# Layer-0 modulation summed on VectorE inside the mixer, and a rebuilt entry to the experts: a four-branch mixer, mixture of experts and adaLN block on one core

## The chip, the cores and the metric

The kernel runs on one core of a Trainium2 chip. The metric is the device time of one launch in microseconds; the time before is 2012.97 us, the median of 3 runs.

## The reference, cut to what matters

For one sequence of 256 tokens and 1024 columns, all in float32:

```python
def forward(x, c):
    x = layer_norm(alpha * x + mixer(x), ln1)
    x = layer_norm(alpha * x + moe(x), ln2)
    for i in range(2):
        mod = silu(c) @ ada_w[i] + ada_b[i]   # nine chunks of 1024: shift, scale and gate of each sublayer
        x = x + 0.5 * gate0 * rmsnorm(ffn(modulate(rmsnorm(x), shift0, scale0)))
        x = x + gate1 * rmsnorm(attention_i(modulate(rmsnorm(x), shift1, scale1)))   # sparse, then differential
        x = x + 0.5 * gate2 * rmsnorm(ffn(modulate(rmsnorm(x), shift2, scale2)))
    return x
```

The mixer projects x, and computes a linear recurrence (a), a gated delta rule (b), stick-breaking attention (c) and gated linear attention (d). Their results, each times w_branch and a sigmoid gate of x, are added and multiplied by w_out. The mixture has 16 experts in 4 groups: each token takes the group whose two best scores sum highest, and in it the two best experts, of 512 columns each. The modulation is, for each of two layers, a product of one vector with a matrix of 1024 x 9216; this change concerns the first 5 x 1024 columns of layer 0, which the first sublayers after the experts need.

## The kernel before, in words

Every engine runs its own list of instructions in order, and semaphores tie the lists together. Matmuls with high precision are made of products of high and low parts (x_hi, x_lo, w_hi, w_lo): ScalarE takes the high part, VectorE the low one. A ring of 1 MB slots holds the weights; SP issues their loads in order, each as the slot's last user is done.

The mixer is laid out by one list, `STEPS`, which all engines go through; each engine runs those steps for which it has a function (`pe_steps`, `act_steps`, `dve_steps`), so the list sets the order of work on every engine. After the projections (until 179 us) come 32 `merge` steps (one for each branch and 128 output columns: 12 matmuls into a bank, a tanh on ScalarE, one or two VectorE products), laid between the steps of branch c (`c_z`, `c_cum`, `c_out` for four pairs of heads, each a chain that goes back and forth among TensorE, ScalarE and VectorE), branch d (`d_gate`, `d_attn`, `d_intra`, 16 `d_chunk`) and branch b (`b_kk` to `b_end`). Some merges are cut into four parts (`merge_part`).

```python
STEPS += [("d_gate",), ("b_pre",)] + [("ada", n) for n in range(2)]
STEPS += [_MERGE[8]] + [("ada", n) for n in range(2, EARLY_ADA)] + [_MERGE[9], ("d_attn",), _MERGE[10], ("d_intra",)]
for c in range(16):
    STEPS += [("d_chunk", c), ("merge_part", 11 + c // 4, c % 4)]
```

`p_ada` multiplies one 1 MB unit of the modulation's matrix with the condition column, as one-column stationary matmuls of 512 columns. Four of the 20 units run in the mixer (the lines above), the rest at the entry, where `fill_ada` puts them between the entry's own steps on TensorE. `ada_drain` copies the sums out on ScalarE and `store_quad` stores them from POOL's queue.

The last eight merges (`split_merge`, from merge 24, the tail) have their gates in split precision, two banks in turn. Then `square_out` multiplies by w_out, tile of 128 tokens by tile, tells `mixer_out` once for each tile, and the entry follows: `row_stats` and `row_scale` (the norm of a tile), `turn_tile` (transposes on TensorE), `take_xT` (scale and shift by column, half of the columns on VectorE and half on ScalarE), the router's 32 matmuls over both tiles (`find_slots`), `route` on VectorE (group scores, the best group, the sort of the tokens by group into 5 tiles, the two best experts), and the gathers (`gather_part`: the sorted rows as matmuls with a permutation, high and low parts apart). The 5 tiles' groups go to `tile_group`, which SP reads before it issues the first expert weights.

In the differential sublayer (`v_differential`, `a_differential`) the heads are rotated (`apply_rope`) after lambda's exponential has come back from ScalarE, and TensorE turns the rotated heads (`turn_heads`, step "roped") before the attention scores.

## Time and profile before

| | us |
|---|---|
| median of 3 runs (2012.7 to 2013.3) | 2012.97 |
| the profiled execution | 2022.09 |
| its span | 2020.4 |
| projections / merges and branches / tail and w_out | 0 to 179 / 179 to 447 / 447 to 510.8 |
| the experts' entry / the experts | 503 to 548 / 548 to 928 |
| four ffn, a sparse and a differential sublayer | 928 to the end |

The profile is of one execution. Times in its rows are microseconds from the span's start. PE is TensorE's matmuls, DVE is VectorE, ACT ScalarE, POOL GpSimd, SP SyncE; PEclk is the granted TensorE clock as a share of full speed. "L2349" is a line of the kernel; where a helper records an operation, its line is the helper's and the tile's name tells what it is. In brackets behind an instruction stands the time for which its engine had idled and what ended it.

### The profile page before, as it was taken

The page shows a single profiled execution, that of the slowest core. Times are in us where ns is not written, and L with a number is a line of the kernel's source. Part 1 is how long each engine was busy: PE and PEld are TensorE (multiplying, and loading weights), DVE is VectorE, ACT ScalarE, POOL GpSimd, SP SyncE. Part 2 cuts the span into 40 slices and gives each one's busy share as a digit, 9 for nine tenths or more (in the row PEclk, how much of TensorE's full clock was granted, in tenths as well). Part 3 has the DMA queues.
Part 4 walks back from the last instruction along what each step waited for, and adds up shares of the span by engine and source line. Part 5 has one row for each costly group of instructions (what it writes and reads, how often), then busy time and mean ns, then how long its engine had stood idle before and what let it go on. Part 6 is the DMA issues. An engine that isn't in the chain of part 4 may idle for free.

```text
span 2020.4 us, 30004 instructions
## 1 busy us (share of the span) xinstructions
PE 1907.1 (94%) x11911; PEld 1638.2 (81%) x11911; DVE 1402.4 (69%) x1912; ACT 977.2 (48%) x1392; POOL 80.7 (4%) x173
## 2 busy tenths in 40 slices
PE   8999999989899999997999987999999999789998
PEld 7988787869488888876999873799989999648997
DVE  3873453636789889797787784587869876646755
ACT  4664401224477777774433545433454445464333
POOL 7000000000000000000000000000000000000000
PEclk9999999989899999997999988999999999899999
DMA  8543432116989999994888630499669957226653
GB/s 247 162 147 126 146 105 84 42 44 249 377 313 355 333 324 355 350 348 161 298 305 292 207 128 21 167 333 326 216 228 325 324 197 242 77 88 210 229 187 105
DMA packets 218567, 442.97 MB, mean 219 GB/s; under 512 B 12940, under 2 KB 163750, under 8 KB 201040
## 3 DMA queue, kind: packets, MB, share of 16 engines
q1 hardware_dynamic: 211888, 424.70, 60.9%
q0 software_dynamic: 6560, 16.63, 2.5%
q8 instruction: 81, 1.33, 0.3%
q14 instruction: 38, 0.31, 0.0%
HBM read 440.16 MB, written 1.14 MB: 218 GB/s over the span
## 4 chain that ended last, share of the span: by engine, by line
PE 66%; DVE 7%; ACT 5%; DMA 2%; issue 1%; SPq 0%; DVEq 0%; ACTq 0%
PE P L810 65%; ACT merged L1772 1%; DVE w_lo L2396 1%; DVE h L2349 1%; ACT w_hi L1806 1%; DVE xs L2349 1%; DMA ring<-in_w_up 1%; DMA ring<-in_ffn_w_up 1%; ACT sparse_slot L1772 1%; ACT proj L1772 1%; ACT st L1772 1%; DVE w_lo L2838 0%; PE P L1431 0%; DVE merged L2342 0%; DMA ring<-in_w_gate 0%
## 5 line engine op out<-in xcount | busy, mean ns | idle before, releaser
L810 PE MATMUL P<-x_parts,w_hi 128*128 128x256 f32 x2496 | 448.4, 282 | 2.7 <-DVE w_lo L2396 2.7
L2396 DVE TENSOR_TENSOR w_lo<-ring,w_hi 128x1024 fp32r<-128x1024 f32 x302 | 352.5, 1220 | 79.4 <-ACT w_hi L1806 78.8
L810 PEld LDWEIGHTS P<-x_parts,w_hi 128*128 128x128 f32 x2496 | 386.2, 188 | 14.2 <-issue 5.2
L810 PE MATMUL P<-w_hi,x_parts 128*128 128x256 f32 (+2 forms) x1504 | 372.6, 334 | 8.6 <-DVE w_lo L2838 4.4
L810 PE MATMUL P<-x_parts,w_lo 128*128 128x256 f32 x1248 | 350.4, 281 | 0.0
L1806 ACT ACTIVATE w_hi<-ring 128x1024 fp32r<-128x1024 f32 x302 | 299.3, 1051 | 99.6 <-DMA ring<-in_ffn_w_down 65.7
L2838 DVE TENSOR_TENSOR w_lo<-ring,w_hi 128x1024 fp32r<-128x1024 f32 x240 | 280.7, 1221 | 32.1 <-ACT w_hi L2045 29.5
L810 PEld LDWEIGHTS P<-w_hi,x_parts 128*128 128x128 f32 x1504 | 256.9, 190 | 43.9 <-issue 12.3
L2045 ACT ACTIVATE w_hi<-ring 128x1024 fp32r<-128x1024 f32 x240 | 240.7, 1052 | 90.1 <-DMA ring<-in_w_up 32.9
L810 PEld LDWEIGHTS P<-x_parts,w_lo 128*128 128x128 f32 x1248 | 235.1, 188 | 0.0
L810 PE MATMUL P<-w_lo,x_parts 128*128 128x256 f32 (+2 forms) x752 | 232.4, 331 | 0.0
L810 PE MATMUL P<-w_hi,hid_hi 128*128 128x512 f32 x512 | 202.5, 396 | 1.4 <-DVE hid_lo L2342 1.4
L810 PE MATMUL P<-w_hi,hid_lo 128*128 128x512 f32 x512 | 202.4, 395 | 0.0
L810 PE MATMUL P<-w_lo,hid_hi 128*128 128x512 f32 x512 | 202.3, 395 | 0.0
L2031 ACT ACTIVATE silu<-P 128x256 f32<-128x256 f32 (+1 forms) x88 | 33.7, 383 | 296.3 <-PE P L810 274.0
L810 PEld LDWEIGHTS P<-w_lo,x_parts 128*128 128x128 f32 x752 | 143.5, 191 | 13.5
L810 PEld LDWEIGHTS P<-w_hi,hid_lo 128*128 128x128 f32 x512 | 96.0, 187 | 23.5
L810 PEld LDWEIGHTS P<-w_hi,hid_hi 128*128 128x128 f32 x512 | 96.2, 188 | 21.5 <-DVE hid_lo L2342 1.6
L810 PE MATMUL P<-xT,ring 128*128 128x256 f32 x448 | 109.7, 396 | 2.6 <-DMA ring<-in_w_in 2.0
L810 PEld LDWEIGHTS P<-w_lo,hid_hi 128*128 128x128 f32 x512 | 96.0, 188 | 19.9
L810 PE MATMUL P<-xm_hi,w_lo 128*128 128x256 f32 x352 | 101.6, 289 | 0.0
L2808 DVE TENSOR_TENSOR hid<-silu,P 128x256 f32<-128x256 f32 (+1 forms) x80 | 33.5, 419 | 97.7 <-ACT silu L2031 97.6
...
## 6 DMA issues: line engine op xcount, KB each, us to landing
...
```

The costliest lines, as they stand in the source:

```text
L810: return pe.matmul(o, l, r, start=start, stop=stop, **kw)
L1772: a.done(act.activation(o, i, fn, **kw), name)
L1806: act.activation(w_hi[:, slot, c:c + half], ring[:, slot, c:c + half], ACT.Copy).then_inc(sem("w_hi"), 1)
L2031: act.activation(silu[p, k % 2, :], P[p, k % 2, 0:S], ACT.Silu).then_inc(sem("silu"), 1)
L2045: act.activation(w_hi[:, n % R, c:c + UNIT // 2], ring[:, n % R, c:c + UNIT // 2], ACT.Copy).then_inc(sem("w_hi"), 1)
L2349: v.done(dve.scalar_tensor_tensor(out=o, in0=x, scalar=s, in1=y, op0=op0, op1=op1), name)
L2396: dve.tensor_tensor(w_lo[:, slot, c:c + half], ring[:, slot, c:c + half], w_hi[:, slot, c:c + half].bitcast(F32), ALU.subtract).then_inc(s ...
L2808: dve.tensor_tensor(x, silu[done:128, k % 2, :], up, ALU.mult).then_inc(sem("hid_part"), 1)
L2838: dve.tensor_tensor(w_lo[:, n % R, c:c + UNIT // 2], ring[:, n % R, c:c + UNIT // 2], w_hi[:, n % R, c:c + UNIT // 2].bitcast(F32), ALU.su ...
```

## The change

What it does:

- Layer-0 modulation. The 20 units of 1 MB leave SP's ring and TensorE's matmuls. The matrix comes as 40 strips of 128 x 1024 (0.5 MB) through POOL's queue into two buffers. VectorE multiplies each strip by its condition column and adds it to one 128 x 1024 sum (`v_strip`); after each eight strips TensorE sums over the partitions with a column of ones (`p_strip_sum`, four matmuls), ScalarE copies the row out (`strips_out`) and POOL stores it. `STRIPS_BEHIND` says behind which step of `STEPS` how many strips go, `STRIP_SUMS` where the five sums go.
- Tail. Gates 0, 2, 3 and 1 of the last branch run ahead of the wait for branch b (`tail_merge`), over six banks; the split halves move in the list.
- Entry. The norm's sums are taken as each bank of w_out ends (`mixer_out` is told four times), the copy of the variance goes, the transposed columns of tile 0 are taken by ScalarE, the router runs tile by tile; tile 0's scale and shift are done by POOL, tile 1's by VectorE; group scores take 5 operations in place of 11, scans are joined; the first four tiles have fixed groups, so only the fifth tile's group is read by SP; high and low parts of the rows are taken tile by tile, and the ada fillers are gone.
- Differential sublayer. Lambda's exponential goes ahead of the values' copy, the rotation ahead of lambda and the gains, the next scores behind the transposes.

```diff
-STEPS += [("d_gate",), ("b_pre",)] + [("ada", n) for n in range(2)]
-STEPS += [_MERGE[8]] + [("ada", n) for n in range(2, EARLY_ADA)] + [_MERGE[9], ("d_attn",), _MERGE[10], ("d_intra",)]
+STEPS += [("d_gate",), ("b_pre",), _MERGE[8], _MERGE[9], ("d_attn",), _MERGE[10], ("d_intra",)]
...
-_put(("b_o", 3), [("tail_lo", 0), ("tail_lo", 1)])
-STEPS += [("y_parts",), _MERGE[23], ("tail_lo", 2), _MERGE[24], ("tail_hi", 3), ("tail_lo", 3), _MERGE[25], ("tail_hi", 4),
-          ("out_parts", 0), ("tail_lo", 4), _MERGE[26], ("out_parts", 1), _MERGE[27], ("tail_hi", 5), ("out_parts", 2), ("tail_lo", 5), _MERGE[28],
+_put(("b_o", 3), [("tail_lo", 0), ("tail_lo", 1), ("tail_lo", 2)])
+STEPS += [("y_parts",), _MERGE[23], ("tail_hi", 3), ("tail_lo", 3), _MERGE[24], ("tail_hi", 4), _MERGE[25], ("tail_lo", 4),
+          ("out_parts", 0), _MERGE[26], ("out_parts", 1), ("tail_hi", 5), _MERGE[27], ("out_parts", 2), ("tail_lo", 5), _MERGE[28],
...
+STRIPS_BEHIND = [(_MERGE[1], 1), (_MERGE[2], 3), (("c_out", 0), 1), (_MERGE[3], 1), (_MERGE[4], 2), (_MERGE[6], 1), (("c_out", 2), 2),
+                 (_MERGE[7], 2), (("c_out", 3), 2), (("b_pre",), 1), (_MERGE[9], 1)]
+STRIPS_BEHIND += [(("merge_part", 11 + c // 4, c % 4), 1) for c in range(16) if c != 7]
+STRIPS_BEHIND += [(("merge_part", 15, 1), 1), (_MERGE[16], 1), (_MERGE[17], 1), (STATE_PARTS[1], 1), (STATE_PARTS[3], 2), (STATE_PARTS[5], 1), (STATE_PARTS[8], 1)]
+STRIP_SUMS = _MERGE[5], _MERGE[8], ("merge_part", 12, 3), ("merge_part", 15, 0), STATE_PARTS[9]
+_k = 0
+for _step, _count in STRIPS_BEHIND:
+    _put(_step, [("strip", k) for k in range(_k, _k + _count)])
+    _k += _count
+for c, _step in enumerate(STRIP_SUMS):
+    _put(_step, [("strip_sum", c)])
...
+TAIL_BANKS = 0, 1, 4, 5, 2, 3, 0, 1
...
+        strip_sum = rowbc[:, 2, :]
+        strip_in = rowbc[:, 3, :], yT[1][:, :, :].rearrange("p a b -> p (a b)")
...
+                k, e = divmod(run, IN_GROUP)
+                if k == GROUPS and not last_group:
+                    sp.wait_ge(sem("tile_group"), 1)
+                    last_group.append(sp.value_load(tile_group[0:1, 0:1], min_val=0, max_val=GROUPS - 1))
+                g = k if k < GROUPS else last_group[0]
                 w = A[name][0].rearrange("(g e) (p t) n -> g e p (t n)", e=IN_GROUP, p=128)
-                return w[bass.ds(g, 1), e, :, half * UNIT:half * UNIT + UNIT].rearrange("o p n -> (o p) n")
+                one = slice(g, g + 1) if k < GROUPS else bass.ds(g, 1)
+                return w[one, e, :, half * UNIT:half * UNIT + UNIT].rearrange("o p n -> (o p) n")
...
-                if n == moe:
-                    sp.wait_ge(sem("tile_group"), 1)
-                    group = [sp.value_load(tile_group[0:1, t:t + 1], min_val=0, max_val=GROUPS - 1) for t in range(TILES)]
...
+            def load_strip(k):
+                if k >= 2:
+                    pool.wait_ge(sem("strip_used"), k - 1)
+                load(strip_in[k % 2], strip_source(A, k), "strip_here%d" % (k % 2))
+            def store_strips(c):
+                pool.wait_ge(sem("ada_out"), c + 1)
+                pool.dma_start(mod_raw[c * D:c * D + D].rearrange("(j n) -> j n", n=256), ada_row[0:128:32, 0:256]).then_inc(sem("ada_stored"), 16)
+            pool.wait_ge(sem("proj_out"), 2 * len(PROJ))
+            for k in range(STRIPS + 2):
+                if k < STRIPS:
+                    load_strip(k)
+                if k >= 9 and k % 8 == 1:
+                    store_strips(k // 8 - 1)
...
+            pool.wait_ge(sem("turnable"), 1)
+            pool.wait_ge(sem("xt_psum1"), 3)
+            g.done(pool.tensor_tensor(xs[:, 0, :], xs[:, 0, :], rowbc[:, 2, :], ALU.mult))
+            g.done(pool.tensor_tensor(xs[:, 0, :], xs[:, 0, :], rowbc[:, 3, :], ALU.add))
+            g.mark("first_rows")
...
+                if parts:
+                    for c in range(2):
+                        part(3, last[1], 0, 0, (c,))
+                        t.tell(part(3, last[1], 1, 0, (c,)), name)
+                else:
+                    t.tell(x, name)
...
+            def tail_merge(d):
+                if d >= 6:
+                    pe.wait_ge(sem("merged"), TAIL + d - 5)
                 if d == 0:
+                    pe.wait_ge(sem("merged"), TAIL - 1)
+                    for ahead in (0, 2):
+                        split_gate(ahead)
+                    pe.wait_ge(sem("ada_out"), ADA_CHUNKS)
+                    split_gate(3)
                     pe.wait_ge(sem("merged"), TAIL)
-                    split_gate(1 - bank, 1, g)
-                w = tail_weights(w, 512)
-                if d == 0:
+                    split_gate(1)
                     t.see("xm")
+                elif d >= 4:
+                    split_gate(d)
+                w = tail_weights(marks["tail"][TAIL_BRANCH_UNIT[d // 4]], 512)
                 for c in range(4):
-                    x = mm3(P[:, bank, S:2 * S], [part[:, c, (d % 4) * 128:(d % 4) * 128 + 128] for part in w],
+                    x = mm3(P[:, TAIL_BANKS[d], S:2 * S], [part[:, c, (d % 4) * 128:(d % 4) * 128 + 128] for part in w],
...
+            def p_strip_sum(c):
+                pe.wait_ge(sem("strip_used"), 8 * c + 8)
+                if c:
+                    pe.wait_ge(sem("ada_out"), c)
+                for j in range(4):
+                    x = mm(P[32 * j:32 * j + 1, STRIP_BANKS[c], 0:256], ones[:, 0:1], strip_sum[:, 256 * j:256 * j + 256])
                 t.tell(x, "ada_used")
...
+                    if i:
+                        turn_tile(1, "turnable")
+                        t.see("xt_dve")
+                    t.see("xt_act")
                     for d in range(DT):
-                        x = mm(P[:, 3, 16 * i:16 * i + 16], xT[:, d, i * 128:i * 128 + 128], wr[:, d, :],
+                        x = mm(P[:, 1, 16 * i:16 * i + 16], xT[:, d, i * 128:i * 128 + 128], wr[:, d, :],
                                start=d == 0, stop=d == DT - 1)
                 t.tell(x, "route_psum")
-                fill_ada(3)
                 t.see("sorting")
...
             def experts():
-                turn_tile(1, "turnable")
-                fill_ada(1)
-                x_taken()
                 find_slots()
-                fill_ada(3)
                 t.see("sorting")
                 pe.wait_ge(sem("rows_hi"), 2)
                 for q, bank in enumerate((7, 6, 2, 3)):
                     gather_part(0, q, bank, 0, rows_hi)
-                fill_ada(2)
                 t.see("sorting")
                 for q, bank in enumerate((7, 6, 2, 3)):
                     t.tell(gather_part(0, q, bank, 1, rows_lo), "x_sorted")
-                fill_ada(ADA_UNITS - late_ada[0])
...
-                        scores(n + 2)
-                    if n + 2 < len(units):
                         values(n + 2)
                     if n == 7:
                         pe.wait_ge(sem("s_read"), 8)
...
                             x = pe.transpose(P[:, 2, (2 * k + j) * 128:(2 * k + j) * 128 + 128],
                                              pr_d[:, k, j * 128:j * 128 + 128], ident[:, :])
                     t.tell(x, "pt")
+                    if n + 2 < len(units):
+                        scores(n + 2)
...
+                table(ACT.Sqrt)
+                row_deviation(0, 2)
+                a.see("xt_psum1")
+                normed_columns(0, range(4))
+                row_deviation(1, 2)
+                normed_columns(0, range(4, 8))
                 table(ACT.Sigmoid)
-                take_xT("ln1")
+                a.see("xt_psum1")
+                normed_columns(1, range(4, 8))
+                act.wait_ge(sem("first_rows"), 1)
+                rows_high(0)
                 a.see("route_psum")
-                f(sc[:, :], P[:, 3, 0:32], ACT.Sigmoid, "sc")
-                a.see("first_rows")
-                for i in range(2):
-                    f(rows_hi[:, i, :, :], xs[:, i, :].rearrange("p (f c) -> p c f", c=DT), ACT.Copy, "rows_hi")
-                ada_drain(EARLY)
+                f(sc[:, :], P[:, 1, 0:32], ACT.Sigmoid, "sc")
+                act.wait_ge(sem("first_rows"), 2)
+                rows_high(1)
...
-                values_out(0)
                 a.see("lam_in")
                 f(st[:, 56:58], st[:, 56:58], ACT.Exp, "lam_exp")
+                values_out(0)
...
+            def v_strip(k):
+                half, c, d = k % 2, k // 8, k % 8
+                if k == 0:
+                    v.see("cond")
+                if d == 0 and c:
+                    dve.wait_ge(sem("ada_used"), c)
+                dve.wait_ge(sem("strip_here%d" % half), (16 * 15 if half else 0) + 16 * (k // 2 + 1))
+                column = cols[:, V_C + d:V_C + d + 1]
+                if d == 0:
+                    ts(strip_sum, strip_in[half], column)
+                else:
+                    stt(strip_sum, strip_in[half], column, strip_sum, ALU.mult, ALU.add)
+                v.mark("strip_used")
...
-                first_pair = True
-                for x in range(4):
-                    for y in range(x + 1, 4):
-                        tt((gs if first_pair else pair).unsqueeze(2), b4[:, :, x:x + 1], b4[:, :, y:y + 1], ALU.add)
-                        if not first_pair:
-                            tt(gs, gs, pair, ALU.max)
-                        first_pair = False
+                gs, both = s(1)[:, 0:8], s(2)[:, 0:16].rearrange("p (g k) -> p g k", k=2)
+                top = s(2)[:, 16:32].rearrange("p (g k) -> p g k", k=2)
+                pairs = s(0).rearrange("p (g k e) -> p g k e", k=2, e=2)
+                tt(both, pairs[:, :, :, 0], pairs[:, :, :, 1], ALU.add)
+                tt(top, pairs[:, :, :, 0], pairs[:, :, :, 1], ALU.max)
+                tt(gs, top[:, :, 0], top[:, :, 1], ALU.add)
+                tt(both[:, :, 0], both[:, :, 0], both[:, :, 1], ALU.max)
+                tt(gs, gs, both[:, :, 0], ALU.max)
...
+                v.see("rows_hi")
+                rows_low(0)
                 v.see("sort_psum")
-                n, c, ends, base = (srt[:, 4 * x:4 * x + 4] for x in range(4))
-                held, slot = srt[:, 16:24].rearrange("p (i g) -> p i g", i=2), srt[:, 24:26]
-                copy(n, P[:, 2, 8:12])
-                ts(c, n, 0.0, None, ALU.is_gt)
-                stt(c, n, 128.0, c, ALU.is_gt, ALU.add)
-                v.done(dve.tensor_tensor_scan(ends, ones[:, 0:4], c, 0.0, ALU.mult, ALU.add))
-                past = srt[:, 28:28 + 4 * TILES].rearrange("p (k g) -> p k g", g=4)
-                tt(past, along(slot_no[:, 0:TILES], 4), over(ends, TILES), ALU.is_ge)
-                v.done(dve.tensor_reduce(srt[:, 48:48 + TILES], past, AX.X, ALU.add))
-                ts(srt[:, 48:48 + TILES], srt[:, 48:48 + TILES], float(GROUPS - 1), None, ALU.min)
-                copy(tile_group[:, 0:TILES], srt[:, 48:48 + TILES], "tile_group")
-                tt(base, ends, c, ALU.subtract)
-                ts(base, base, 128.0, -1.0, ALU.mult, ALU.add)
-                tt(held, P[:, 2, 0:8].rearrange("p (i g) -> p i g", i=2), over(base, 2), ALU.add)
-                tt(held, held, s(4)[:, 0:8].rearrange("p (i g) -> p i g", i=2), ALU.mult)
-                v.done(dve.tensor_reduce(slot, held, AX.X, ALU.add))
+                tt(held, P[:, 2, 0:8].rearrange("p (i g) -> p i g", i=2), hot, ALU.mult)
+                v.done(dve.tensor_reduce(rank, held, AX.X, ALU.add))
+                stt(past, rank, 128.0, past, ALU.is_gt, ALU.mult)
+                tt(slot, rank, first_of, ALU.add)
+                tt(slot, slot, past, ALU.add)
+                n = srt[:, 0:4]
+                ts(n, P[:, 2, 8:12], 128.0, None, ALU.is_gt)
                 for i in range(2):
                     ts(to_slot[:, i, :], slot_no[:, :], slot[:, i:i + 1], None, ALU.is_equal, name="sorting" if i else None)
-                v.see("rows_hi", 2)
-                for i in range(2):
-                    tt(rows_lo[:, i, :, :], xs[:, i, :].rearrange("p (f c) -> p c f", c=DT), rows_hi[:, i, :, :].bitcast(F32), ALU.subtract,
-                       "sorting" if i else None)
+                v.see("rows_hi")
+                rows_low(1)
+                low_at(expert_at["w_gate", 0, 0])
+                tt(n, n, slot_no[:, 0:4], ALU.mult)
+                v.done(dve.tensor_reduce(srt[:, 4:5], n, AX.X, ALU.add))
+                copy(tile_group[:, 0:1], srt[:, 4:5], "tile_group")
...
+                for i in range(2):
+                    dve.wait_ge(sem("proj_out"), proj_before[0] + 15 + i)
+                    apply_rope(i, D + 512, 8)
+                    v.mark("roped")
                 v.see("lam_exp")
...
+                for c in range(2):
+                    v.see("mixer_out")
+                    if i and c:
+                        v.mark("unit_used")
+                    q = slice(c * 512, c * 512 + 512)
+                    stt(xs[:, i, q], xs[:, i, q], 2 * DN_ALPHA, P[:, 4 + 2 * i + c, :], ALU.mult, ALU.add)
+                    v.done(dve.bn_stats(st[:, 20 + 6 * c:26 + 6 * c], xs[:, i, q]))
+                row_moments(i)
```

## Rows read from the trace of the kernel before

**Rows 1.** Engine totals on the page: busy us, share of the span, instructions.
```profile
PE 1907.1 (94%) x11911; PEld 1638.2 (81%) x11911; DVE 1402.4 (69%) x1912; ACT 977.2 (48%) x1392; POOL 80.7 (4%) x173
```

**Rows 2.** Table of stretches: us, busy time by engine, granted clock, DMA share, GB/s.
```profile
179.00:230.00 51.00, 51.00 (x260) 41.82 (x259) 19.03 (x24) 23.21 (x30) 0.00 (x0) 1.00 0.31 103
...
260.00:320.00 60.00, 60.00 (x376) 51.11 (x375) 27.35 (x68) 4.16 (x7) 0.00 (x0) 1.00 0.33 106
...
450.00:453.00 3.00, 0.27 (x1) 0.27 (x2) 2.36 (x4) 0.74 (x2) 1.69 (x4) 0.77 0.69 156
453.00:458.00 5.00, 5.00 (x24) 5.00 (x25) 2.07 (x2) 0.00 (x0) 0.00 (x0) 0.50 1.02 355
...
522.00:530.00 8.00, 8.00 (x42) 4.37 (x42) 4.73 (x20) 4.05 (x3) 0.00 (x0) 0.50 1.01 424
...
544.00:548.00 4.00, 0.00 (x0) 0.00 (x0) 2.82 (x5) 2.94 (x3) 0.00 (x0) 0.90 1.02 426
...
560.00:920.00 360.00, 357.28 (x1631) 289.94 (x1630) 318.00 (x307) 263.08 (x293) 3.70 (x7) 1.00 0.95 340
...
1733.00:1738.00 5.00, 4.25 (x24) 3.63 (x22) 4.67 (x9) 1.70 (x3) 0.00 (x0) 0.50 0.00 0
```

**Rows 3.** What SP's queue waited for in 560 to 920: total us, times, longest.
```profile
SPq L616 <- PE P L810: 300.4, 112, 5.1
```

**Rows 4.** Operations on one tile (mod_w): ns min/median/max, first and last start.
```profile
L2828 DVE SCALAR_TENSOR_TENSOR merged<-mod_w,cols,merged x52: 1273/1280/1285, 989.5 to 1890.0; 128x1024 f32<-128x1024 f32 x52
```

**Rows 5.** Groups of TensorE's instructions, whole span: busy us, mean ns, idle before.
```profile
L810 PE MATMUL P<-ring,cols 128*1 128x512 f32 x160 | 24.2, 651 | 0.0
...
L810 PE MATMUL P<-merged,ones 128*1 128x256 f32 x104 | 8.0, 377 | 0.8 <-DVE merged L2831 0.8
```

**Rows 6.** DMA issues of the whole span: count, KB each, median us to landing.
```profile
rowbc<-in_post_norm POOLq DMA_DIRECT2D x6, 512.0 KB, 5.8
```

**Rows 7.** DMA issues in the quiet stretch 945 to 955, same columns.
```profile
rowbc<-in_post_norm POOLq DMA_DIRECT2D x1, 512.0 KB, 3.7
```

**Rows 8.** Timeline of branch c, 196 to 214: start us, us, engine line op.
```profile
200.20 0.96 DVE L2349 SCALAR_TENSOR_TENSOR c_e<-c_zs 128x768 f32<-128x768 f32 x1 [1.67 <-ACT c_zs L1772]
...
209.66 0.84 ACT L1772 ACTIVATE c_w<-c_w 128x768 f32<-128x768 f32 x1
...
211.39 0.88 PE L810 MATMUL P<-c_w,sb_v 128*64 128x256 f32 x8
```

**Rows 9.** Timeline of branch d, 232 to 258.
```profile
234.69 0.91 DVE L2536 MEMSET d_reset<- 128x1024 f32 x1 [0.28 <-DVE merged L2349]
...
236.00 3.60 PE L810 MATMUL P<-ring,cols 128*1 128x512 f32 x16
...
255.52 1.23 DVE L2342 TENSOR_TENSOR rowbc<-tri,small 128x1024 f32<-128x1024 f32 x1
...
255.54 2.05 PE L810 MATMUL P<-gl_q,gl_k 128*128 128x128 f32 x16 [1.64 <-DVE gl_k L2342]
```

**Rows 10.** Timeline of the experts' entry, 503 to 549.
```profile
510.79 4.47 PE L810 MATMUL P<-ring,cols 128*1 128x512 f32 x40
...
519.32 6.46 PE L810 MATMUL P<-wr,xT 128*128 128x16 f32 x32 [1.58 <-DVE xT L2345]
...
525.88 0.20 ACT L1772 ACTIVATE sc<-P 128x32 f32<-128x32 f32 x1 [6.66 <-PE P L810]
...
535.81 2.00 PE L810 MATMUL P<-to_slot,rows_hi 128*128 128x128 f32 x16 [1.28 <-DVE to_slot L2346]
...
548.30 0.77 PE L810 MATMUL P<-w_hi,x_parts 128*128 128x512 f32 x1 [4.42 <-DVE w_lo L2838]
```

**Rows 11.** Timeline of the differential sublayer, 1716 to 1740.
```profile
1732.41 1.97 PE L1566 MATMUL P<-ident,proj 128*128 128x128 f32 x8 [7.67 <-DVEq L268]
```

**Rows 12.** What TensorE waited for in branch b, 320 to 450.
```profile
PE P L810 <- DVE b_vn L2342: 2.3, 1, 2.3
```

**Rows 13.** Groups of POOL's instructions, whole span: busy us, mean ns, idle before.
```profile
L763 POOL MEMSET merged<- 128x1024 f32 x4 | 3.8, 953 | 49.0 <-PE P L810 49.0
```

274 lines of the change are left out of this document (113 added, 161 removed).

## Prediction

> **What bounds the kernel now.** I read the engine totals first: TensorE is busy 94% of the span, VectorE 69% [rows 1]. The table of stretches [rows 2] then shows where that average breaks. In the mixer's merges TensorE is busy 51.00 of 51.00 us (179 to 230) and 60.00 of 60.00 (260 to 320), and VectorE only 19.03 and 27.35. In the experts (560 to 920) TensorE has 357.28 of 360.00, and SP, which issues the weight loads, spent 300.4 us there waiting for TensorE to free a buffer [rows 3]. So weights are not late in that stretch, and whatever the experts' entry saves or loses moves the end by the same amount. The soft places are the gaps in TensorE's order: 450 to 453, the entry (503 to 548), and 1724.7 to 1732.4 in the differential sublayer. After two of them the granted clock is 0.50, the lower level of 1.2 GHz [rows 2]. The change touches all three gaps, and it puts new VectorE work into the stage that has none.
>
> The sum is made against the profiled execution (2022.09 us, span 2020.4), which is 9.1 us over the median of 2012.97; I apply the difference to the median. A measurement of this kernel tells some 0.2% (4 us) from no change.
>
> **Mixer: 40 strips.** Removed: 160 one-column matmuls, 24.2 us of TensorE [rows 5]. Only two groups of 3.6 us lie among the merges (the first at 236.00 [rows 9]); the rest fill holes at the entry. SP loses 20 loads of 1 MB. Added: 40 VectorE operations on 128x1024. The nearest row, the same multiply-add in later layers, is 1.28 us [rows 4], so 51 us in all. Added too: five sums on TensorE (eight such matmuls cost 8.0/13 = 0.6 us [rows 5]; four are needed, I take 0.6), five small ScalarE copies, and 40 loads of 512 KB on POOL's queue. There are two buffers, so load k is issued when strip k-2 is done. A load of that size landed 3.7 us after issue where the queue had little else [rows 7], 5.8 us as a median of six others beside busier queues [rows 6]. The mixer's DMA share is 0.31 to 0.33 [rows 2], so I take 3.7, and 3.8 with the semaphore. The ends are no wait at all and 5.8.
>
> I replayed the four engines' orders from merge 0 to the end of branch d with the rows' durations. Without the change this gives c_out(1), c_out(3) and d_attn on TensorE at 211.1, 232.9 and 255.1; the trace has 211.39, 233.28 and 255.54. With the change:
> - Branch c. Strips 1 to 3 stand on VectorE ahead of c_e of head pair 2, strip 4 too. Strip 0 ends at 198.1, load 2 then lands at 202.0, load 3 at 203.7, load 4 at 207.2, strip 4 ends at 208.5. So c_e starts at 208.5 instead of 200.20 [rows 8]. In before the exponential that c_out(1) needs ended at 210.5 and c_out(1) began at 211.39 [rows 8]: 0.9 us of slack. The later chain is unchanged, so c_out(1) starts at 218.8 (+7.7). Strips 5 to 7 and 8 to 10 add 3.7 and 2.7 in the same manner: c_out(3) at 247.0, +14.1.
> - Branch d. Strips 11 to 14 stand ahead of d's first VectorE step, which moves from 234.69 to 255.6 (+21). From there the VectorE and ScalarE chain takes the same 20.8 us (234.69 to 255.5 [rows 9]); b_pre's 2.5 and strip 15's 1.3 follow on VectorE. TensorE meanwhile had merge 8, the two ada groups and merge 9 in before, and waited 1.64 us [rows 9]. Now the second sum stands between merge 8 and merge 9 in TensorE's order and waits for strip 15, which is behind b_pre. So TensorE stands from 255 to 280, then runs the sum and merge 9 partly at the lower clock (5.2 becomes 7.3 us, as after the gap in 450 to 453 [rows 2]), and d_attn starts at 288.4: +33.3.
> - Chunks of d. With 15 strips VectorE's 27.35 of 60.00 [rows 2] becomes some 47, still below TensorE, one strip in each chunk's idle time. The sums and chunks where a merge's product also falls add 2. Branch d ends at **+35** us.
> With loads that are never late it is +25, with 5.8 us loads +47. POOL waits for VectorE at each load; behind it on POOL stand only the stores of the sums and the loads of the layer norm's rows and of x, first needed at the entry: free, unless the last strip is late by tens of us.
> Strips 32 to 39 lie in branch b, where VectorE is the last to arrive in four of TensorE's waits, the longest 2.3 us [rows 12]. Eight strips of 1.28 on the path would be 10; most fall into ScalarE's turns: +2 (0 to +5).
>
> **Tail: -6 (-7 to -3).** Four gate products come ahead of the wait for branch b's end; 24 matmuls took 5.0 us at the lower clock [rows 2], so each product is some 2.5 at the higher and the four cover the gap. The 3 us gap (TensorE busy 0.27 of 3.00) and what the next 5.0 us lose to the clock [rows 2] go: 2.7 + 2.5, and a little of the hi/lo order. What is late next is at most the split halves on VectorE, at 2.36 of 3.
>
> **Entry: -12 (-17 to -7).** In before w_out ends at 510.8; then come a norm over two banks, the router over both tiles (6.46 us at the lower clock), route, sort, the two gathers and the first gate at 548.30 [rows 10], after 4.42 us in which the weights were late, because they wait for the sorted groups and the DMA share is 1.0 up to there [rows 2]. With the change the chain from 510.6 is: second tile's last bank 0.66 + 0.71, moments to scale 2.1, transposes 1.1 to 2, columns 2.4, router of the second tile alone 1.6 to 3.2, scores 0.4, route 2.9 (six small VectorE operations of 0.2 and one scan less than 4.3), counts 1.3 to 2, short sort and to_slot 2.5 to 3.5, two gathers of 2.0, x_parts 2.5: about 22 to 27 us with releases, the first gate at 532 to 538. Weights for four static tiles are there: slots of w_out free from 490 on, and 20 MB of ada units no longer pass through the ring. TensorE is idle more without its fillers, so I take the half-clock end, 536. Tile 0's scale and shift move to POOL, two two-input operations that start after its transposes, near 509.5. On ScalarE the high parts of these rows (2.1 us) now stand ahead of the scores, which are due near 520, so POOL has until 518: cover of 4.2 us for each. No row shows POOL at this; its nearest, a 128x1024 fill, is 0.95 [rows 13], and VectorE's like product is 1.25. I take them as hidden; at 8 us each the scores would come 7.6 us late.
> The Trainium skill ("GPSIMD Engine Reference", 3.1 Elementwise) has 4497 ns for a two-input operation of 2048 elements, so an estimate of 2.25 us here, and the sum would stay as it is.
>
> **Differential: -8 (-11 to -6).** TensorE waits 7.67 us for the rotated heads [rows 11] behind the lambda exponential, two 1.23 us products and smaller steps, and runs at 0.50 after it [rows 2]. The rotation now goes ahead: ready at 1724 instead of 1732.3. The gap goes, the clock stays up. Scores placed behind the transposes: 0 (plus or minus 2), since the softmax chain on VectorE and ScalarE bounds that loop.
>
> Sum: 35 + 2 - 6 - 12 - 8 = **+11**: 2024 us. Ends: 25 + 0 - 7 - 17 - 11 = -10 and 47 + 5 - 3 - 7 - 6 = +36.
>
> **Rivals.**
> 1. *The strips are hidden* (chance 0.12, the other side). VectorE idles 32 of 51 us in branch c; if its strips run in those holes, the mixer costs nothing and 26 us are gained: 1987. For it: the idle share. Against: the idle time is the latency of one chain with 0.9 us of slack, VectorE runs in order, and the second sum stands where it stands. It decides at c_out(1): starting before 213, and d_attn before 260.
> 2. *Loads are never late* (0.14). The order alone costs +25; with the entry between -17 and -12, 25 + 1 - 6 - 17 - 8 = -5 (2008), or 2012. For it: the light DMA load. Against: 3.7 us of landing.
> 3. *POOL's loads are slow* (0.13): 5.8 us each, mixer +47, total +23: 2036. For it: six such loads had that median [rows 6].
> The Trainium skill ("SBUF — State Buffer", two separate sides) says that a DMA issued from GpSimd can be held while VectorE runs a two-port mode, as the descriptors can't be written then; it speaks for this rival, and no row of mine tells how often that would hit here.
> 4. *POOL holds the scores* (0.08). If its two products take 8 us each, the entry gains 12 - 7.6 = 4 and the total is +19: 2032. For it: an unseen price, and everything behind the scores waits. Against: the cover.
> The forecast has 0.53.
>
> **How the numbers follow.** Faster: rival 1 and most of rival 2 (0.12 + 0.12) = 0.24. Same: the rest of rival 2 and the lower edge of the forecast (0.06), 0.08. Slower: 0.47 + 0.13 + 0.08 = 0.68. The range 2001 to 2040 leaves out rival 1 (0.12) and the outer edges of the others. The forecast's own range is 2013 to 2032.
>
> **What would show it.** In the changed profile: strips of 1.28 us on VectorE; a wait of some 7 us before c_out(1) and one of over 20 us before the second sum; branch d ending at 362; no gap at the tail; w_out's end at 542 (510.8 + 35 + 2 - 6), the first gate near 567 (+31 - 12), and everything after it later by 19 until the differential sublayer gives 8 back. A TensorE that is busy all through 179 to 290 would prove me wrong.

## The result, and the profile after

The changed kernel is slower. Its median is 2045.28 us (four runs, 2042.09 to 2047.76) against 2013.13 for the kernel before beside it (four runs, 2012.7 to 2018.5): a ratio of 1.0153, 95% interval 1.013 to 1.0176, or +32 us. That is above the range on record. The profiled execution took 2044.03 us (span 2042.3).

The engine totals of the changed kernel's page, which answer [rows 1], say little: 17 us of matmuls are gone, 46 us of VectorE's work are new.

```profile
PE 1889.9 (93%) x11791; PEld 1635.9 (80%) x11791; DVE 1448.0 (71%) x1939; ACT 980.8 (48%) x1402; POOL 108.3 (5%) x220
```

A ledger says more. It compares, between the two profiled executions, the first or last start of one group of TensorE's instructions at the end of each stage; "here" is what the stage adds, "forecast" the prediction's term for it.

| up to | before | after | shift | here | forecast |
|---|---|---|---|---|---|
| d_attn | 255.5 | 296.8 | +41.3 | +41.3 | +33.3 |
| branch b's first product | 326.9 | 369.8 | +42.9 | +1.6 | +2 |
| tail's first merge | 446.5 | 493.4 | +46.9 | +4.0 | +2 |
| w_out, first product | 487.1 | 527.9 | +40.8 | -6.1 | -6 |
| w_out, last product | 510.5 | 549.5 | +39.0 | -1.8 | 0 |
| first gate of the experts | 548.3 | 582.0 | +33.7 | -5.3 | -12 |
| end of the sparse sublayer | 1279.4 | 1306.9 | +27.5 | -6.2 | 0 |
| first attention score of the differential one | 1735.1 | 1754.4 | +19.3 | -8.2 | -8 |
| last score | 1772.4 | 1794.3 | +21.9 | +2.6 | 0 |
| the end | 2003.4 | 2025.3 | +21.9 | 0 | |

So 21.9 us lie between the two profiles; the medians lie 32 apart, as before's profiled execution stood 9 us over its median and after's 1 us under. The changed execution had reached the first `c_out` 1.4 us sooner (196.08 against 197.43), ahead of anything that the change edits, so the mixer's own cost up to d_attn is 42.6.

The mixer, from the timeline of the changed kernel (start us, us, engine, line, operation, and in brackets the idle time before it and what ended it). `rowbc<-yT,cols,rowbc` and `rowbc<-rowbc,cols` are the strips.

```profile
199.21 0.53 POOL L641 DMA_DIRECT2D yT<-in_ada_w  x1 [1.37 <-DVEq L273]
...
207.50 1.28 DVE L2370 SCALAR_TENSOR_TENSOR rowbc<-rowbc,cols 128x1024 f32<-128x1024 f32 x1 [2.33 <-DMA rowbc<-in_ada_w]
...
208.94 0.96 DVE L2370 SCALAR_TENSOR_TENSOR c_e<-c_zs 128x768 f32<-128x768 f32 x1 [0.15 <-DVE rowbc L2370]
...
219.31 1.55 PE L829 MATMUL P<-c_w,sb_v 128*64 128x256 f32 x8 [9.19 <-ACT c_w L1793]
...
221.91 0.53 POOL L641 DMA_DIRECT2D yT<-in_ada_w  x1 [12.24 <-DVEq L273]
...
228.17 1.28 DVE L2370 SCALAR_TENSOR_TENSOR rowbc<-yT,cols,rowbc 128x1024 f32<-128x1024 f32 x1 [4.71 <-DMA yT<-in_ada_w]
...
254.13 0.53 POOL L641 DMA_DIRECT2D yT<-in_ada_w  x1 [4.89 <-DVEq L273]
...
260.34 1.28 DVE L2370 SCALAR_TENSOR_TENSOR rowbc<-yT,cols,rowbc 128x1024 f32<-128x1024 f32 x1 [5.11 <-DMA yT<-in_ada_w]
...
263.98 0.91 DVE L2550 MEMSET d_reset<- 128x1024 f32 x1 [0.39 <-DVE rowbc L2370]
...
287.01 1.28 DVE L2370 SCALAR_TENSOR_TENSOR rowbc<-yT,cols,rowbc 128x1024 f32<-128x1024 f32 x1
...
288.41 1.03 PE L829 MATMUL P<-rowbc,ones 128*1 128x256 f32 x8 [28.70 <-DVEq L273]
...
289.37 5.88 PE L829 MATMUL P<-xT,ring 128*128 128x256 f32 x16
...
296.81 1.95 PE L829 MATMUL P<-gl_q,gl_k 128*128 128x128 f32 x16
```

The strips of 1.28 us stand on VectorE ahead of c_e, which starts at 208.94 where before had 200.20 [rows 8]. TensorE then waits 9.19 us for c_w, and `c_out(1)` starts at 219.31 in place of 211.39. Branch d's first VectorE step starts at 263.98 instead of 234.69 [rows 9]. The second sum waits 28.70 us for strip 15 at 287.01, behind both of b_pre's products, and merge 9 behind it takes 5.88 us. In 190 to 300 TensorE waited 28.7 us for the sum and 12.8 for c_w in three waits; in 179 to 260 before had 2.2 in all.

The table of stretches (columns as in [rows 2]) shows branch c with holes, the long wait, merge 9 partly at the lower of the clock's two levels, the tail and w_out without a gap, and the entry:

```profile
190.00:220.00 30.00, 20.81 (x105) 17.05 (x105) 14.58 (x16) 9.86 (x13) 2.64 (x5) 0.92 0.37 123
255.00:288.00 33.00, 4.71 (x22) 3.80 (x20) 18.83 (x19) 8.54 (x9) 1.58 (x3) 0.62 0.32 112
288.00:297.00 9.00, 8.59 (x34) 6.48 (x35) 1.14 (x3) 0.38 (x1) 1.10 (x2) 0.68 0.18 59
...
493.00:513.00 20.00, 20.00 (x168) 19.92 (x167) 11.20 (x14) 9.84 (x15) 1.08 (x2) 1.00 0.60 197
...
550.00:582.00 32.00, 19.06 (x90) 18.10 (x88) 22.83 (x47) 17.98 (x27) 9.17 (x14) 0.55 0.25 86
```

### The profile page after: what moved, and what is told of

The parts are those of the page before. It is cut to its first block, busy times and chain, and to the rows that moved or that the text cites. A ratio compares the mean times of both kernels' runs of the same rounds, so it can differ in the third digit from the quotient of the medians.

```text
span 2042.3 us, 29756 instructions
## 1 busy us (share of the span) xinstructions
PE 1889.9 (93%) x11791; PEld 1635.9 (80%) x11791; DVE 1448.0 (71%) x1939; ACT 980.8 (48%) x1402; POOL 108.3 (5%) x220
## 4 chain that ended last, share of the span: by engine, by line
PE 65%; DVE 8%; ACT 5%; issue 1%; DMA 1%; DVEq 0%; SPq 0%; ACTq 0%
PE P L829 64%; ACT merged L1793 1%; DVE w_lo L2410 1%; DVE h L2370 1%; ACT w_hi L1827 1%; ACT sparse_slot L1793 1%; DMA ring<-in_ffn_w_up 1%; DVE xs L2370 1%; DVE proj L2370 1%; ACT st L1793 0%; PE P L1460 0%; DVE st L3109 0%; DVE merged L2363 0%; DVE h L3128 0%; DVE st L3126 0%
## 5 line engine op out<-in xcount | busy, mean ns | idle before, releaser
L2042 ACT ACTIVATE silu<-P 128x256 f32<-128x256 f32 (+1 forms) x88 | 33.7, 383 | 291.0 <-PE P L829 268.4
L829 PEld LDWEIGHTS P<-xT,ring 128*128 128x128 f32 x448 | 88.8, 204 | 18.2 <-issue 2.6
```

The lines of the kernel that those rows point to most:

```text
L829: return pe.matmul(o, l, r, start=start, stop=stop, **kw)
L2042: act.activation(silu[p, k % 2, :], P[p, k % 2, 0:S], ACT.Silu).then_inc(sem("silu"), 1)
```

## The experiments

**1. The kernel before, unchanged.** Measures what a second profile of one program shows.

> The kernel before, unchanged, profiled once more. The first profiled execution took 2022.1 us where the other runs took 2012.7 to 2018.5, and 10 us of the change's 32 us between medians are not in the difference of the two profiles (2022.1 to 2044.0). Theory: the first profile of before lost some 9 us in places that its other executions do not lose (it is later than the changed kernel's by 1.4 in the projections, 3 in branch b's first rows, 2 to 4 from the last experts to the first ffn and 2.5 in the sparse sublayer, none of which the change edits). Then this profile is near 2013 and faster in those very places. Rival: profiling itself costs 9 us on this kernel; then this one is near 2022 with the same stretches as the first.

It took 2016.88 us; 15 runs of the kernel before in that call ran from 2008.76 to 2022.13. Two stretches in the first profile and then in this one, where the same work stands 1.35 and 4.5 us earlier:

```profile
330.00:340.00 10.00, 9.25 (x32) 7.21 (x33) 4.30 (x10) 1.19 (x2) 0.00 (x0) 0.66 0.61 210
420.00:430.00 10.00, 10.00 (x39) 7.89 (x38) 0.69 (x1) 0.00 (x0) 0.00 (x0) 0.66 0.18 65
```

```profile
328.65:338.65 10.00, 9.25 (x47) 7.55 (x48) 4.60 (x11) 2.56 (x4) 0.00 (x0) 1.00 0.65 210
415.50:425.50 10.00, 10.00 (x39) 7.83 (x38) 0.69 (x1) 0.00 (x0) 0.00 (x0) 0.66 0.18 64
```

In the first stretch the clock was 0.66 in one execution and 1.00 in the other, with the same program: the 16 products of one merge took 5.31 us there and 3.72 here, and the first profile lost 2.9 us in all. The second dip is in both, under the same work, so it explains next to nothing. By the start of the tail this execution was 4.5 us ahead (1.35 of them already at the first `c_out`), at its end 5.2. So 5.2 of the 9 us are differences between two executions, in places where nothing was changed, 2.9 of them at one dip of the clock; the theory's 2013 was not reached, and what the remaining 4 us are stays open. Profiling itself is no cost of 9 us: this profiled execution lies within the others.

**2. Sixteen strips into VectorE's waits.** The strips are the same, but the first 16 stand where VectorE waits for ScalarE (inside c_z, c_w and d_gate); the second sum stands behind merge 9; a few strips in branch b are moved to its output steps.

```diff
+GAPS = {("w", 0): 0, ("z", 2): 2, ("w", 1): 4, ("z", 3): 6, ("w", 2): 8, ("w", 3): 10, ("d", 0): 12, ("d", 1): 14}
...
-STRIP_SUMS = _MERGE[5], _MERGE[8], ("merge_part", 12, 3), ("merge_part", 15, 0), STATE_PARTS[9]
+STRIP_SUMS = _MERGE[5], _MERGE[9], ("merge_part", 12, 3), ("merge_part", 15, 0), STATE_PARTS[9]
...
                 stt(c_e[:, hp % 2, :, :], c_zs[:, hp % 2, :, :], -1.0, c_zs[:, hp % 2, :, :], ALU.mult, ALU.min, "c_dve")
+                gap("z", hp)
                 v.see("c_act")
```

> The changed kernel with the same 40 strips, loads and sums, but 16 of them moved: two each behind c_w of pairs 0 to 3 and behind c_e of pairs 2 and 3, four into two waits of branch d's gate, none ahead of a chain; the second sum behind merge 9; in branch b's state steps they stand behind b_o(0), b_o(1) and ahead of b_w(3). Theory (what costs is that strips and their loads stand ahead of chains in VectorE's order): c_out(1) near 211, d_attn near 256, branch d's end 40 us earlier than in the changed kernel, total 1996 to 2006. Rival (the strips' own 51 us of VectorE, or POOL's loads, do not fit beside these stages wherever they stand): gains under 20 us, total above 2025.

2009.32 us (ten runs), ratio 0.997 (0.9949 to 0.999) to the kernel before; by medians 36 us under the changed kernel. From its timeline:

```profile
203.96 1.28 DVE L2370 SCALAR_TENSOR_TENSOR rowbc<-rowbc,cols 128x1024 f32<-128x1024 f32 x1
...
214.16 0.88 PE L829 MATMUL P<-c_w,sb_v 128*64 128x256 f32 x8
...
256.05 1.03 PE L829 MATMUL P<-rowbc,ones 128*1 128x256 f32 x8 [5.46 <-DVEq L273]
...
260.77 3.78 PE L829 MATMUL P<-gl_q,gl_k 128*128 128x128 f32 x16 [3.69 <-DVE gl_k L2363]
```

Two strips, the first of them at 203.96, now run while ScalarE has c_e, and c_out(1) starts with no wait, 14.0 us after c_out(0), as in before. Left are 5.46 us ahead of the sum and 3.69 for gl_k: d_attn at 260.77 instead of 296.8. Its loads landed no sooner than in the changed kernel (issues in 184 to 420, KB each, median us to landing; the changed kernel first, this one second):

```profile
rowbc<-in_ada_w POOLq DMA_DIRECT2D x18, 512.0 KB, 4.3
yT<-in_ada_w POOLq DMA_DIRECT2D x17, 512.0 KB, 4.1
```

```profile
rowbc<-in_ada_w POOLq DMA_DIRECT2D x19, 512.0 KB, 4.4
yT<-in_ada_w POOLq DMA_DIRECT2D x18, 512.0 KB, 5.1
```

So the same strips, with the same or slower loads, cost 42.6 us up to d_attn or 2.5 (counted from the first `c_out`: 100.7 and 60.6 us, 58.1 in before), depending on where they and the second sum stand; experiment 3 takes the sum's place by itself.

**3. The second sum alone, behind merge 9.**

```diff
-STRIP_SUMS = _MERGE[5], _MERGE[8], ("merge_part", 12, 3), ("merge_part", 15, 0), STATE_PARTS[9]
+STRIP_SUMS = _MERGE[5], _MERGE[9], ("merge_part", 12, 3), ("merge_part", 15, 0), STATE_PARTS[9]
```

> The changed kernel with one step moved: the second sum stands behind merge 9 in place of ahead of it in TensorE's order. Theory: TensorE runs merge 9 in the wait for strip 15; d_attn starts 7 us earlier than 296.8 (5.2 of the merge and 2 of the lower clock), total 2037 to 2040. Rival: the wait only moves to d_attn, which needs the same VectorE chain; gain under 2 us, total 2043 to 2046.

2038.29 us (four runs), ratio 1.0115 (1.009 to 1.014).

```profile
291.46 1.03 PE L829 MATMUL P<-rowbc,ones 128*1 128x256 f32 x8 [23.39 <-DVEq L273]
...
293.13 3.35 PE L829 MATMUL P<-gl_q,gl_k 128*128 128x128 f32 x16 [0.64 <-ACT ada_row L1793]
```

Merge 9 has run ahead, the wait for strip 15 is still 23.39 us. Counted from its own first c_out (198.7), d_attn comes after 94.4 us, against 100.7 in the changed kernel: 6.3 us back, near the theory's 7. The sum's place is that much of it; the strips' lateness is the rest.

**4. Short loads.** From the third strip on each load brings 64 of a strip's 1024 columns (32 KB), so that the modulation's sums are left out for most columns.

```diff
+                n = D if k < 2 else 64
-                load(strip_in[k % 2], strip_source(A, k), "strip_here%d" % (k % 2))
+                load(strip_in[k % 2][:, 0:n], strip_source(A, k)[:, 0:n], "strip_here%d" % (k % 2))
```

> The changed kernel with every strip load from the third on cut to 64 of 1024 columns (32 KB in place of 512): VectorE's 40 operations keep their size and place, so the modulation's sums are of stale columns; only the loads get short. Theory (strips that wait for their loads make a third of the mixer's loss; the order makes the rest): loads land in about 2 us, c_out(1) near 215 in place of 219.3, d_attn near 280 in place of 296.8, total 2028 to 2034. Rival (the transfer's size does not matter: the fixed part of each load or VectorE's place in the order is all): d_attn stays above 292.

2035.92 us (four runs), ratio 1.0101 (1.0065 to 1.0137). The loads land sooner by 1.5 and 2.0 us:

```profile
rowbc<-in_ada_w POOLq DMA_DIRECT2D x18, 32.0 KB, 2.8
yT<-in_ada_w POOLq DMA_DIRECT2D x17, 32.0 KB, 2.1
```

d_attn starts at 291.2, 94.3 us after the first c_out (100.7 in the changed kernel); TensorE still waits 6.36 us before c_out(1) and 25.57 before the sum. Neither theory's number came out: with the changed order, loads of a sixteenth of the size give back some 6 of the mixer's 42 us; with the order of experiment 2, full loads give back 40.

The slowest loads did not get short with their size. Two stretches of this run, from the issue of a 32 KB load to its strip, where the first landed in 2.0 us:

```profile
203.50:205.60 2.10, 2.10 (x11) 1.87 (x10) 1.17 (x2) 0.00 (x0) 1.07 (x2) 1.00 0.08 16
219.90:225.50 5.60, 5.60 (x24) 4.09 (x21) 1.56 (x2) 0.81 (x1) 1.07 (x2) 0.72 1.05 365
```

In the second the DMA engines were full (share 1.05) of two weight loads of 1 MB that SP had issued at 217.78 and 218.19. The load issued at 250.34, again behind SP's weight loads, took 5.3 us to its strip, at a share of 1.07.

**5. Half of merge 10 ahead of d_attn** (on top of experiment 2), to fill its last 9 us of waits; the second sum stands behind that half.

```diff
-STEPS += [("d_gate",), ("b_pre",), _MERGE[8], _MERGE[9], ("d_attn",), _MERGE[10], ("d_intra",)]
+STEPS += [("d_gate",), ("b_pre",), _MERGE[8], _MERGE[9], ("merge_part", 10, 0), ("merge_part", 10, 1), ("d_attn",),
+          ("merge_part", 10, 2), ("merge_part", 10, 3), ("merge_rest", 10), ("d_intra",)]
```

> The kernel of the run gaps with half of merge 10 moved ahead of branch d's attention on TensorE, and the second sum behind that half. There TensorE waits 5.5 + 3.7 us for strip 15 and for the gate's chain, as the ada matmuls that used to fill that place are gone. Theory: 2.9 us of matmuls move into the wait, and less of the clock is lost behind it: d_intra, counted from the first c_out, 3 to 6 us earlier than in gaps. Rival: what bounds branch d from there is the VectorE chain behind d_attn, so TensorE waits as long ahead of d_intra; under 1 us.

2010.13 us (ten runs), ratio 0.9967 (0.9946 to 0.9988): nothing gained.

```profile
258.19 4.33 PE L830 MATMUL P<-xT,ring 128*128 128x256 f32 x12 [13.64 <-DVE merged L2364]
```

Merge 10 needs a bank that merge 8's VectorE product frees, and that product stands behind the whole of d_gate and b_pre on VectorE: 13.64 us of waiting, and d_attn 69.5 us after the first c_out instead of 60.6. The theory fell, and not by its rival: a filler must not depend on the engine that is late.

**6. Entry: tile 1's transposes ahead of the router, tile 0's products back on VectorE** (on top of experiment 2).

```diff
-            g.done(pool.tensor_tensor(xs[:, 0, :], xs[:, 0, :], rowbc[:, 2, :], ALU.mult))
-            g.done(pool.tensor_tensor(xs[:, 0, :], xs[:, 0, :], rowbc[:, 3, :], ALU.add))
...
+                turn_tile(1, "turnable")
                 for i in range(2):
                     if i:
-                        turn_tile(1, "turnable")
                         t.see("xt_dve")
...
+                dve.wait_ge(sem("xt_psum1"), 3)
+                layer_affine(0, 2, 3)
```

> The kernel of the run gaps with tile 1's transposes ahead of the router's first half on TensorE, and tile 0's scale and shift on VectorE in place of POOL (two 1.23 us products in VectorE's wait). Theory (two things at the entry lengthen its chain: VectorE's scaling of tile 1 takes 2.84 us in place of 0.81 while POOL's two-input product runs, and tile 1's transposes wait for the first half of the router): the scaling is back at 0.8 us, the router's second half ends some 4 us earlier, w_out's last matmul to the first gate 28 to 29 us in place of 32.5. Rival (the scaling is slow for another reason; or the router's first half, now later, is what the scores wait for): scaling above 2 us or a stretch of 31.5 us or more.

2003.19 us (ten runs), ratio 0.9933 (0.9909 to 0.9956). The entry of the changed kernel first, then this one's:

```profile
550.90 2.34 POOL L736 TENSOR_TENSOR xs<-xs,rowbc 128x1024 f32<-128x1024 f32 x1 [20.29 <-PE P L845]
...
553.33 2.34 POOL L737 TENSOR_TENSOR xs<-xs,rowbc 128x1024 f32<-128x1024 f32 x1
553.38 2.84 DVE L2366 TENSOR_SCALAR xs<-xs,st 128x1024 f32<-128x1024 f32 x1
...
555.18 3.56 PE L829 MATMUL P<-wr,xT 128*128 128x16 f32 x16 [4.46 <-ACT xT L1793]
...
562.71 3.57 PE L829 MATMUL P<-wr,xT 128*128 128x16 f32 x16 [2.17 <-ACT xT L1793]
...
574.12 3.68 PE L829 MATMUL P<-to_slot,rows_hi 128*128 128x128 f32 x16 [3.03 <-DVE to_slot L2367]
...
577.60 3.62 PE L829 MATMUL P<-to_slot,rows_lo 128*128 128x128 f32 x16
...
581.96 0.79 PE L829 MATMUL P<-w_hi,x_parts 128*128 128x512 f32 x1 [0.75 <-ACT x_parts L1793]
```

```profile
512.62 0.81 DVE L2363 TENSOR_SCALAR xs<-xs,st 128x1024 f32<-128x1024 f32 x1
...
513.58 1.94 PE L842 MATMUL P<-ident,xs 128*128 128x128 f32 x8 [3.61 <-DVE xs L2363]
...
515.31 6.85 PE L826 MATMUL P<-wr,xT 128*128 128x16 f32 x32
```

In the changed kernel VectorE's scaling of tile 1 took 2.84 us while POOL's second product ran (553.33 to 555.67); here it is 0.81. Tile 1's transposes then follow without the router in front, and both router halves run back to back. From w_out's last product to the first gate it is 29.3 us here, 32.5 in the changed kernel and in experiment 2, 37.8 before.

**7. Entry: matmuls that only keep TensorE busy** (on top of experiment 2; 16, 10 and 10 products whose result nobody reads, ahead of the router, the counts and the gathers), and **8. fewer of them** (8, 3 and 5).

```diff
+            def keep_busy(n):
+                for _ in range(n):
+                    mm(P[:, 0, 0:256], ident[:, :], ones256[:, :])
...
+                keep_busy(16)
                 for i in range(2):
...
                 find_slots()
+                keep_busy(10)
                 t.see("sorting")
```

> The kernel of the run gaps with 36 matmuls of 128x256 on constants added on TensorE at the experts' entry, in three of its waits: 16 ahead of the router's first half, 10 behind its second, 10 behind the counts (into a bank that nothing else reads). Theory (with its fillers gone TensorE runs the whole entry at a granted clock of 0.50): the gathers go back from 3.7 us to 2.0 each and the counts from 2.7 to 1.3, the stretch from w_out's last matmul to the first gate shrinks from 32.5 to 27 to 29 us. Rival (the clock is not the entry's limit, or the added matmuls stand in the way as much as they help): 31.5 us or more.

> As the run warm, with 8, 3 and 5 added matmuls in place of 16, 10 and 10. There the gathers ran at the full clock (2.08 and 1.95 us) but the added matmuls themselves held the router's first half up by 2.4 us and the counts by 4 us, and the stretch from w_out's last matmul to the first gate was 34.1 us against 32.5 without them. Theory (the clock is a real part of the entry, and the added matmuls were only too many): the gathers stay near 2 us each and the stretch is 28 to 30 us. Rival (it takes the long busy stretch to get the clock back): gathers at 3.6 us, stretch 32 us or more.

The first took 2002.48 us (ten runs), ratio 0.9941 (0.992 to 0.9961), with 34.1 us from w_out to the first gate:

```profile
513.41 1.85 PE L829 MATMUL P<-wr,xT 128*128 128x16 f32 x16
...
521.77 7.53 PE L829 MATMUL P<-ones,ident 128*128 128x256 f32 x20
...
534.38 2.08 PE L829 MATMUL P<-to_slot,rows_hi 128*128 128x128 f32 x16
```

The gathers are at 2.08 and 1.95 us again, as before [rows 10], in place of 3.68 and 3.62. But the added work was late itself: it held the router's first half to 513.41, and at the lower clock the second batch took 7.53 us, ahead of the counts. Each theory had one half. With fewer, the stretch is 29.3 us and the gathers 2.13 and 1.95 (one run, 2004.29). The total doesn't follow the stretch: the median of the first is 7 us under that of experiment 2, whose stretch is 1.6 us shorter, in another call and with overlapping runs (1997.48 to 2012.3, and 1999.17 to 2013.83). So totals don't rank these kernels, and only the stretches are read here.

**9. Experiments 2, 6 and 8 together** (7, 3 and 5 added products).

```diff
+                keep_busy(7)
+                turn_tile(1, "turnable")
                 for i in range(2):
                     if i:
-                        turn_tile(1, "turnable")
...
+                keep_busy(3)
                 t.see("sorting")
...
+                keep_busy(5)
                 t.see("sorting")
```

> The kernel of the run turn_first (strips in the waits, tile 1's transposes ahead of the router, tile 0's scale and shift on VectorE) with 7, 3 and 5 added matmuls on constants at the entry. Theory: the stretch from w_out's last matmul to the first gate goes from 29.3 to 25 to 27 us, and the total is 1998 to 2003, 0.6 to 0.9% below before. Rival (the clock comes back only after longer busy stretches): stretch 29 us or more, total as turn_first.

1997.99 us (six runs), against 2019.36 for the kernel before in that call: ratio 0.9902 (0.9876 to 0.9927). It beats both kernels. From w_out's last product to the first gate it is 27.0 us. Its first gather, 2.23 us, and that gate, from its timeline:

```profile
531.60 2.23 PE L826 MATMUL P<-to_slot,rows_hi 128*128 128x128 f32 x16
...
536.85 0.50 PE L826 MATMUL P<-w_hi,x_parts 128*128 128x512 f32 x1 [1.24 <-ACT x_parts L1798]
```

**10. The rotation alone, in the kernel before.**

```diff
-                values_out(0)
                 a.see("lam_in")
                 f(st[:, 56:58], st[:, 56:58], ACT.Exp, "lam_exp")
+                values_out(0)
...
+                for i in range(2):
+                    dve.wait_ge(sem("proj_out"), proj_before[0] + 15 + i)
+                    apply_rope(i, D + 512, 8)
+                    v.mark("roped")
                 v.see("lam_exp")
```

> The kernel before with one part of the change alone: in the differential sublayer the rotation goes ahead of lambda and the gains on VectorE, and lambda's exponential ahead of the values' copy on ScalarE (the order of the scores and of the last low half stays). Theory: the 7.67 us wait ahead of the heads' transposes goes, and the half-clock stretch behind it: 5 to 8 us faster than before. Rival: the wait goes on to the scores or the softmax rows behind it, as the products that are passed now come later: under 2 us.

2005.65 us (six runs), ratio 0.9943 (0.9923 to 0.9963). Between its sparse sublayer's end and its first score the lead over the kernel before grows by 8.6 us: the term of -8 stands.

**11. The scores' old place, in the kernel of experiment 9.**

```diff
                     if n + 2 < len(units):
+                        scores(n + 2)
                         values(n + 2)
...
-                    if n + 2 < len(units):
-                        scores(n + 2)
```

> The kernel of the run all_three with one step of the differential sublayer as in the kernel before: the scores of two units later stand ahead of the transposes on TensorE, no longer behind them. From the first to the last of these score matmuls the profiles show 36.6 to 40.1 us in every kernel with the change's order and 37.2 to 38.4 in those with the order of before. Theory (the moved scores lose 2 to 3 us, since TensorE now stands at the transposes, 8.5 us in 6 waits for VectorE, with nothing ahead of them): the stretch shrinks by 2 to 3 us against all_three's, the total by as much. Rival (the spread is the clock's): within 1 us.

1997.41 us (six runs, 1990.39 to 2005.29), ratio 0.9897 (0.9864 to 0.993): the total can't tell it from experiment 9. The stretch can. The score products (first and last start in the row; the changed kernel, then this one) lie within 39.9 and 35.9 us:

```profile
L829 PE MATMUL P<-w_hi_slot,rowbc x64: 272/375/480, 1754.4 to 1794.3; 64*128 64x128 f32 x32, 64*128 64x256 f32 x32
```

```profile
L826 PE MATMUL P<-w_hi_slot,rowbc x64: 272/375/480, 1713.2 to 1749.1; 64*128 64x128 f32 x32, 64*128 64x256 f32 x32
```

With the old order four profiles have 35.9 to 38.4 us there (before, the control, experiments 10 and 11), with the changed one all nine have 39.9 to 41.0 (the 36.6 of the expectation is in none of them). The means lie 3 us apart.

## Why the prediction was wrong, step by step

The sign held, and so did the mixer's mechanism: strips ahead of chains in VectorE's order. The sizes of the terms for the mixer, branch b and the entry, the moved scores and the base of the sum did not. The sum's own ends, -10 and +36, hold the +32; the range put on record, 2001 to 2040, left out the upper edge.

1. **Mixer, +35: mis-sized, it was +42.9.** The step that failed is "I take 3.7" for a load's landing. c_out(1) came at 219.31 (218.8 forecast), c_out(3) 4.5 us later than forecast and the gate 8.4; counted from the first c_out, which was 1.4 us early, the delays are some 1.9, 5.9 and 9.7 us. The good fit at c_out(1) was in part luck. The gate chain from 263.98 to gl_k took what it did before. Five loads lie on the path to the gate. From issue to strip they took 4.8, 3.8, 6.3, 4.2 and 6.7 us, together 6.8 over the 3.8 each that the forecast allows; the rest of the 9.7 was not taken apart. The two slowest were issued at 221.91 and 255.58, the latter right behind another at 254.13 (6.2 us), all within 4 us behind weight loads of SP; the DMA share was 1.05 in 221.9 to 228.2 and 1.02 in 254.1 to 260.3. Experiment 4 shows that their own size is not the reason: the loads that stand there in place of those of 221.91 and 254.13 still took 5.6 and 5.3 us at 32 KB. For the same reason its 6 us are no bound on what loads cost. Ahead of the strip at 228.17 VectorE idled for 4.71 of the 6.3 us, so a hold by VectorE, as rival 3 has it, can be only a small part there. (No run moves the weight loads, so that these made the strips' loads late is read from the traces.) A mean DMA share of 0.31 said nothing about the moment of issue. Rival 3 (5.8 us, mixer +47) was thus partly the case. After the waits the clock was lower too, in places that the replay took at full speed: c_out(1)'s eight products took 1.55 us where before had 0.88 [rows 8].
2. **Rival 1 by another order.** The idle share of VectorE was real cover, but only for strips placed in the waits (experiment 2); behind merges they stood in the chain, as the forecast had argued.
3. **Branch b, +2 (0 to +5): mis-sized, some +6.** The ledger's +4.0 is too little, as the dip of experiment 1 lies in this stage of the first profile. From branch b's first product to the tail's first merge, the three profiles with this stage unchanged (before, the control, experiment 10) have 114.0 to 119.6 us, mean 116.7; the three with the changed kernel's strips (it and experiments 3 and 4) have 120.9 to 123.6, mean 122.7. What failed is "most fall into ScalarE's turns": a strip stood just ahead of b_vn, and TensorE waited 1.74 us there, 0.29 in the control. The kernels with these strips moved have 117.8 to 125.7, so that the place found in experiment 2 is not shown to be better here. Where the rest is lost was not tried by itself:

```profile
440.52 1.28 DVE L2370 SCALAR_TENSOR_TENSOR rowbc<-yT,cols,rowbc 128x1024 f32<-128x1024 f32 x1 [4.77 <-ACT b_dm L1793]
...
442.53 1.13 PE L829 MATMUL P<-b_vn,b_kd 64*128 64x128 f32 x8 [1.74 <-DVE b_vn L2373]
```

4. **Tail, -6: -6.1.** The gap is gone, the clock 1.00 over 493 to 513. The -1.8 in w_out was not forecast.
5. **Entry, -12 (-17 to -7): -5.3, beyond the range's end.** Three things were mis-sized. Router halves of 3.56 and 3.57 us and gathers of 3.68 and 3.62: I had taken the half clock as the end of some terms, but 2.0 for each gather, and with the fillers gone the clock was 0.55 in the whole stretch. The POOL products were indeed hidden from the scores (2.34 us each; rival 4 fell), but I asked only when POOL ends, not what VectorE could do meanwhile: its scaling went from 0.81 to 2.84 us. And tile 1's transposes stood behind the router's first half, which waited 4.46 us for ScalarE's columns of tile 0. Experiment 6 gives 3.2 us for the latter two together, experiment 8 as much for the clock, experiment 9 5.5 for all.
The Trainium skill ("SBUF — State Buffer", SBUF: two separate sides) says that VectorE in a two-port mode and a GpSimd operation exclude each other for a whole instruction. The trace agrees in the main: the scaling, 0.81 us alone, started 0.05 us after POOL's product and ended 0.55 us behind its end, while statistics of 0.69 us beside POOL's first product kept their 0.69. That the scaling runs in such a mode is not shown by the rows. The Trainium skill's "GPSIMD Engine Reference" (3.1 Elementwise), on which the prediction's estimate of 2.25 us rests, agrees as well, with 2.34 measured.
6. **Differential, -8: -8.2, then +2.6 back.** The rotation is confirmed alone (experiment 10). "Scores placed behind the transposes: 0 (plus or minus 2)" was wrong: they cost some 3 us (experiment 11); which wait makes the 3 us was not read.
7. **Experts to sparse: -6.2 where nothing was forecast.** Most of it is spread between executions. From the first gate to the end of the sparse sublayer, the three profiles with this part unchanged (before, the control, experiment 10) have 731.1, 728.9 and 727.3 us, the ten with the change 725.0 to 730.2. The means, 729.1 and 727.3, lie 2 us apart, and whether the fixed groups give that was not tried and stays open.
8. **The base.** I applied the difference to the median although the profiled execution stood 9 us above it. Part of those 9 us were dips of the clock that one execution has and another hasn't (experiment 1), and one of them hides 2.9 us of branch b's cost in the ledger. Between the profiles the shift was +21.9, the same ledger against the control's profile ends at +27.1, and between medians it is +32. The median of before itself is loose: 2012.97 of three runs, 2016.08 of 15 in another call.
